# A hybrid encoder layer: order of the prologue and of the first output strip, row norms on GpSimd, recurrence in halves

### What does this kernel compute?

```python
x = layer_norm(x, ln_in_g, ln_in_b)
q, k, v, u = split(x @ w_in)                      # 512, 128, 128, 512 columns
a = window_attention(q, k, v, sinks)              # own chunk of 64 and two before
# h_t = A h_{t-1} + B u_t (complex, diagonal), y = Re(C h) + d * u
s = gelu(y); s = s * sigmoid(s @ w_glu + b_glu)
h = layer_norm(alpha * x + concat(a, s) @ w_out)
g, up = split(h @ w_gate_up)
y = layer_norm(alpha * h + (silu(g) * up) @ w_down)
```

### What does the change do?

- Strip 2's transposes come after the state tables; `cache_tr` and `state_tables` come after strip 1's projections. Chunk states of a strip are interleaved with the transposes of a later strip (`states_turning`).
- The norm of the rows of strips 2 to 5 is applied by GpSimd, not ScalarE. `expand_c` is done in two parts, at other places.
- Strip 4's chunk states and their rotation come before its attention, not after it. The attention of strip 4 has strip 5's u, k and v projections between its tiles (`FILL`), and VectorE does the recurrence in halves between the tiles' `norm`.
- For strips 4 to 7, scan and back rotation go in two halves of 8 of the 16 state columns; the first half has its own semaphore.
- In the loop (strips 5 to 8) one u projection is moved behind the gate matmuls and one transpose group is moved into the attention.

```diff
+FILL = ((0, 1), (2,), (3,), (8, 9))
@@ TensorE
-                        if s >= NPREV:
+                        if s > NPREV:
                             pe.wait_ge(at_ex, 2 * (row0(s) + TILES[s]))
                         elif s > 0:
                             pe.wait_ge(s_fr, s)
...
-                        pe.wait_ge(s_fr, s)
+                        pe.wait_ge(s_fr, s + 1 if s == NPREV else s)
...
-                        if ct == 0:
+                        if ct == 0 and s < SAMP:
+                            pe.wait_ge(h_half, s - NPREV + 1)
+                        if ct == (2 if s < SAMP else 0):
                             pe.wait_ge(h_rdy, s - NPREV + 1)
...
                         if s > NPREV:
                             mix(s - 1, m)
+                        else:
+                            proj(s + 1, FILL[m])
...
-                for s in range(3):
+                def states_turning(s, nxt):
+
+                    transposes("x", nxt, (0, 1))
+                    states(s, (0,))
+                    transposes("x", nxt, (2,))
+                    states(s, (1,))
+                    transposes("x", nxt, (3,))
+                    states(s, (2, 3))
+
+                for s in range(2):
                     transposes("x", s)
-                    if s == 2:
-                        cache_tr()
-                        state_tables()
                     proj(s, range(4))
-                states(0)
-                transposes("x", 3)
-                states(1)
+                cache_tr()
+                state_tables()
+                states_turning(0, 2)
+                proj(2, range(4))
+                states_turning(1, 3)
                 proj(3, range(6))
-                states(2)
-                transposes("x", 4)
-                proj(4, range(0, 5))
+                states_turning(2, 4)
+                proj(4, range(4))
+                conv_tables()
                 states(3)
-                proj(4, range(5, 10))
-                conv_tables()
-                for s in range(NPREV, NSTRIP):
+                proj(4, range(4, 10))
+                states_turning(4, 5)
+                attention(NPREV)
+                ssm_out(NPREV)
+                proj(5, (4, 5))
+                glu(NPREV, 0)
+                proj(5, (6,))
+                glu(NPREV, 1)
+                proj(5, (7,))
+                for s in range(NPREV + 1, NSTRIP):
@@ ScalarE
                     ev_tT("x", s)
-                    ln0(s + 1)
-                    if s == 2:
-                        ev_state_tables()
+                    if s == 0:
+                        ln0(1)
+                    if s == NPREV - 1:
+                        expand_c(0)
...
+                    if s == 1:
+                        ev_state_tables()
@@ VectorE
+                def scan_half(half):
+                    scan(8 * half * (NC + 1), (8 * half + 8) * (NC + 1), rho[:].rearrange("p j s -> p (j s)"))
+
+                def turn_half(s, half):
+
+                    js = slice(8 * half, 8 * half + 8)
                     for comp in range(2):
-                        tt(mslot(M, comp), mslot(G, comp), cosT[:], ALU.mult)
+                        tt(mslot(M, comp)[:, js], mslot(G, comp)[:, js], cosT[:, js], ALU.mult)
...
+                        ins = dv.tensor_tensor(out=Hb[:, js, comp, :], in0=mslot(M, comp)[:, js, 0:NC],
+                                               in1=mslot(G, 1 - comp)[:, js, 0:NC], op=op)
...
+                            ins.then_inc(h_rdy if half else h_half, 1)
...
                 cprod(Bbr, Bbi, 8, d_wb)
+                expand_b()
                 ln0(2)
-                expand_b()
                 ln0(3)
                 dv.wait_ge(d_xb, 4)
                 cprod(Cqr, Cqi, 9, d_wc)
-                ln0(4)
...
-                for s in range(NPREV):
-                    states_prev(s)
+                states_prev(0)
+                ln0(4)
+                states_prev(1)
+                states_prev(2)
                 ln0(5)
+                states_prev(3)
+                rotate(4)
+                norm(4, 0)
+                scan_half(0)
+                norm(4, 1)
+                turn_half(4, 0)
+                norm(4, 2)
+                scan_half(1)
+                norm(4, 3)
+                turn_half(4, 1)
+                carry(4)
+                y_skip(4)
+                ln0_stats(6)
+                cat_ssm(4)
+                ln0_means(6)
@@ GpSimd
                 ln0(2)
+                ln0_apply(2)
                 ln0(3)
+                expand_bm()
+                ln0_apply(3)
                 bias_rows()
-                expand_bm()
                 ln0(4)
-                pl.wait_ge(a_cm, 1)
-                wait_acc_written(pl, ("kmm", 3))
...
+                ln0_apply(4)
                 ln0(5)
...
+                ln0_apply(5)
+                pl.wait_ge(a_cm, 2)
+                wait_acc_written(pl, ("kmm", 3))
```

More of the change, by code:

```diff
@@ L47 @@
 TP_SEQ = []
-for _s in range(3):
-    TP_SEQ += [("x", _s, g) for g in range(4)]
+TP_SEQ += [("x", _s, g) for _s in range(2) for g in range(4)]
 TP_SEQ += [("cache",)] + [("wst", g) for g in range(8)]
-TP_SEQ += [("x", _s, g) for _s in (3, 4) for g in range(4)]
-for _s in range(4, NSTRIP):
+TP_SEQ += [("x", _s, g) for _s in range(2, 6) for g in range(4)]
+TP_SEQ += [("att", 4, m) for m in range(4)]
+for _s in range(5, NSTRIP):
     if _s > 5:
-        TP_SEQ += [("h", _s - 2, g) for g in range(4)]
-    TP_SEQ += [("att", _s, m) for m in range(min(3, TILES[_s]))]
+        TP_SEQ += [("h", _s - 2, g) for g in range(2)]
+    TP_SEQ += [("att", _s, 0)]
+    if _s > 5:
+        TP_SEQ += [("h", _s - 2, g) for g in (2, 3)]
+    TP_SEQ += [("att", _s, 1)]
     if _s + 1 < NSTRIP:
-        TP_SEQ += [("x", _s + 1, g) for g in range(4)] + [("att", _s, 3)]
+        TP_SEQ += [("x", _s + 1, 0), ("att", _s, 2)] + [("x", _s + 1, g) for g in (1, 2, 3)] + [("att", _s, 3)]
 TP_SEQ += [("h", _s, g) for _s in (SAMP - 1, SAMP) for g in range(4)]
@@ L80 @@
     ACC_SEQ += [(("proj", _s, n), "act") for n in range(len(proj_groups(_s)))]
-ACC_SEQ += [(("proj", 4, n), "act") for n in range(10)]
+ACC_SEQ += [(("proj", 4, n), "act") for n in range(4)]
 ACC_SEQ += [(("kmm", c), "act") for c in range(4)]
-for _s in range(4, NSTRIP):
+ACC_SEQ += [(("proj", 4, n), "act") for n in range(4, 10)]
+FILL = ((0, 1), (2,), (3,), (8, 9))
+for _m in range(4):
+    ACC_SEQ += [(("proj", 5, n), "act") for n in FILL[_m]]
+    ACC_SEQ += [(("pv", 4, _m, kv), "dve") for kv in range(2)]
+ACC_SEQ += [(("ssm", 4, c), "dve") for c in range(4)]
+ACC_SEQ += [(("proj", 5, n), "act") for n in (4, 5)] + [(("glu", 4, c), "act") for c in (0, 1)]
+ACC_SEQ += [(("proj", 5, 6), "act")] + [(("glu", 4, c), "act") for c in (2, 3)] + [(("proj", 5, 7), "act")]
+for _s in range(5, NSTRIP):
     for _m in range(4):
@@ L91 @@
         ACC_SEQ += [(k, "act") for k in kvo_groups(_s + 1)]
-        ACC_SEQ += [(("proj", _s + 1, n), "act") for n in U_GROUPS[:2]]
+        ACC_SEQ += [(("proj", _s + 1, 0), "act")]
     ACC_SEQ += [(("ssm", _s, c), "dve") for c in range(4)]
@@ L95 @@
         if _s + 1 < NSTRIP:
-            ACC_SEQ += [(("proj", _s + 1, U_GROUPS[2 + _h]), "act")]
+            ACC_SEQ += [(("proj", _s + 1, U_GROUPS[1 + _h]), "act")]
         ACC_SEQ += [(("glu", _s, c), "act") for c in (2 * _h, 2 * _h + 1)]
+    if _s + 1 < NSTRIP:
+        ACC_SEQ += [(("proj", _s + 1, U_GROUPS[3]), "act")]
 ACC_SEQ += [(("mix", SAMP, _m, h), "dve") for _m in range(2) for h in range(2)]
@@ L707, in attention @@
                             values(s, m)
+                        if 1 <= m < TILES[s]:
+                            attn_tr(s, m - 1)
                         if s > NPREV + 1 and m < 2:
                             transposes("h", s - 2, (2 * m, 2 * m + 1))
-                        if 1 <= m < TILES[s]:
-                            attn_tr(s, m - 1)
-                        if m == TILES[s] - 1 and s == SAMP:
+                        if m == TILES[s] - 1 and s in (NPREV, SAMP):
                             attn_tr(s, m)
-                    if s < SAMP:
-                        transposes("x", s + 1, (0, 1))
+                        if m == 2 and NPREV < s < SAMP:
+                            transposes("x", s + 1, (0,))
@@ L717, in _ @@
+                    if NPREV < s < SAMP:
+                        transposes("x", s + 1, (1, 2))
                 pe.wait_ge(id_in, 16)
-                for s in range(3):
+                def states_turning(s, nxt):
[6 more added lines that the diff above has]
+                for s in range(2):
@@ L737, in _ @@
                     if s + 1 < NSTRIP:
-                        transposes("x", s + 1, (2,))
-                    states(s, (1,))
-                    if s + 1 < NSTRIP:
                         transposes("x", s + 1, (3,))
-                    states(s, (2, 3))
+                    states(s, (1, 2, 3))
                     if s + 1 < NSTRIP:
@@ L752, in _ @@
```

(109 more changed lines are left out.)

18 lines of the change are left out of this document (8 added, 10 removed).

### What did one profiled run look like?

The page is one execution under the profiler, slowest core; times in us unless marked ns, Lnnn a source line. Parts: engine busy times, 40 slices in busy tenths (PEclk is TensorE's granted clock), DMA queues, the critical chain, the costliest instruction groups (busy, mean ns, idle before and its releaser), DMA issues. The chain is left out here.

```text
span 1150.8 us, 22570 instructions; the slowest of 8 cores (1136.1 to 1150.8 us)
## 1 busy us (share of the span) xinstructions
PE 953.4 (83%) x8708; PEld 539.0 (47%) x8708; DVE 519.8 (45%) x898; ACT 387.1 (34%) x573; POOL 254.1 (22%) x213
## 2 busy tenths in 40 slices
PE   1559895888887988785529889999999999999997
PEld 1237553544544535444205445544656534665543
DVE  6897735654654744646202113254213244223254
ACT  5575436253464463344303113111113111113120
POOL 2253004080142240412001002132002143001142
PEclk9866677899898997996759889999999999999999
DMA  9931006747228326533088985412654511664021
GB/s 214 232 82 44 34 1 115 176 83 167 87 39 196 94 39 161 121 103 99 37 210 153 205 163 143 96 55 95 161 129 106 133 55 67 157 144 98 14 73 73
DMA packets 175975, 128.22 MB, mean 111 GB/s; under 512 B 144960, under 2 KB 156992, under 8 KB 175360
## 3 DMA queue, kind: packets, MB, share of 16 engines
q1 hardware_dynamic: 166352, 103.95, 32.4%
q0 software_dynamic: 9520, 22.84, 14.0%
HBM read 125.54 MB, written 35.86 MB: 140 GB/s over the span
## 5 line engine op out<-in xcount | busy, mean ns | idle before, releaser
L1638 PE MATMUL d_gb<-d_hT,d_wgu 128*128 128x512 bf16 (+1 forms) x2112 | 353.9, 330 | 34.1 <-DMA d_wgu<-wgu_nat 19.0
L1638 PEld LDWEIGHTS d_gb<-d_hT,d_wgu 128*128 128x128 bf16 x2112 | 208.0, 99 | 180.2 <-issue 48.8
L1740 DVE TENSOR_TENSOR d_actT<-d_gb,d_sgq 128x512 bf16<-128x512 f32 (+1 forms) x132 | 73.4, 558 | 291.8 <-PE d_gb L1638 248.0
L1650 PE MATMUL d_gb<-d_wdn,d_actT 128*128 128x512 bf16 x792 | 173.6, 382 | 8.1 <-DVE d_z L1701 8.1
L1672 ACT ACTIVATE d_sgq<-d_gb 128x512 bf16<-128x512 f32 (+1 forms) x132 | 64.4, 490 | 265.0 <-PE d_gb L1638 256.7
L1650 PEld LDWEIGHTS d_gb<-d_wdn,d_actT 128*128 128x128 bf16 x792 | 77.7, 98 | 102.9 <-issue 11.8
L501 PE MATMUL ACC<-tT,w_inb 128*128 128x512 bf16 (+1 forms) x288 | 75.3, 422 | 27.9 <-ACT a_uprev L806 6.4
L1771 POOL TENSOR_TENSOR d_r1q<-d_r1q,d_B 128x1024 f32<-128x1024 f32 x18 | 42.3, 2348 | 235.0 <-DVE d_r1q L1692 235.0
L691 PE MATMUL ACC<-w_outb,catT 128*128 128x512 bf16 x288 | 72.9, 399 | 13.6 <-DVE catT L1312 6.8
L483 PE MATMUL TP<-identb,xb 128*128 128x128 bf16 x416 | 39.6, 258 | 48.1 <-ACT xb L767 34.8
L1680 ACT ACTIVATE d_z<-d_z,d_nmr,d_rstd 128x1024 f32<-128x1024 f32 x17 | 21.1, 1241 | 144.6 <-DVE d_nmr L1713 144.6
(11 more groups left out here) (190 smaller groups left out, 1197.2 us busy)
## 6 DMA issues: line engine op xcount, KB each, us to landing
d_wgu<-wgu_nat SPq DMA_DIRECT2D x132, 256.0 KB, 4.0
wgu_nat<-w_gate_up POOLq DMA_DIRECT2D x32, 352.0 KB, 6.4
z_sc<-xr SPq DMA_DIRECT2D x18, 512.0 KB, 9.0
d_r1q<-z_sc SPq DMA_DIRECT2D x18, 512.0 KB, 5.2
xt<-xprev SPq DMA_DIRECT2D x16, 512.0 KB, 18.6
xt<-xmain SPq DMA_DIRECT2D x16, 512.0 KB, 6.1
xr<-xmain SPq DMA_DIRECT2D x16, 512.0 KB, 4.6
y_main<-d_yo SPq DMA_DIRECT2D x16, 512.0 KB, 2.8
```

The source lines that it names most:

```text
L1638: ins = pe.matmul(gu_bank(u, g)[:, 0:cn], lhsT=wgu[b][:, kt, g * 128:(g + 1) * 128], rhs=hT[p % 2][:, kt, c0:c0 + cn], start=kt == 0, stop ...
L1650: ins = pe.matmul(gq[6 + h][:], lhsT=actT[:, j, n * 128:(n + 1) * 128], rhs=wdn[:, j, h * 512:(h + 1) * 512], start=j == 0, stop=j == NJ - 1)
L1740: dv.tensor_tensor(out=actT[:, j, c0:c0 + cn], in0=gu_bank(u, 1)[:, 0:cn], in1=sgq[u % 2][:, 0:cn], op=ALU.mult).then_inc(am, 1)
```

### How fast was the old version?

| | |
|---|---|
| median of 3 runs | 1153.11 us (1151.2 to 1261.12) |
| the profiled execution | 1152.33 us |
| its span, slowest of 8 cores | 1150.8 us (others from 1136.1) |
| TensorE busy | 953.4 us, 83% |
| VectorE / ScalarE / GpSimd busy | 519.8 / 387.1 / 254.1 us |
| span from 0 to 250 us: TensorE / VectorE / ScalarE busy | 170.6 / 170.3 / 127.5 us |

### What did the forecast say?

It took the front stage to be bound by TensorE waiting for inputs, with VectorE the longest chain behind it. Gains of 12 + 12 + 8.7 + 7 = 40 us, less about 7, gave 1120 us, range 1105 to 1136.

### Did it help?

Change in run time: -1.5%.

The changed kernel took 1137.48 us (median of 4 runs, 1136.43 to 1222.03). The kernel before took 1155.3 us (median of 4 runs, 1151.2 to 1261.12). In some executions the cores of one die run slower; the medians of this document count them, the ratios leave them out. The ratio is 0.9853, with a 95% interval of 0.9814 to 0.9892: 1.5% faster, some 17 us. The forecast was 1120 us with a range up to 1136 us, so the time lies outside it and the gain is half of what was forecast.

The account below looks back on a forecast made before the run.

Parts of the forecast that it names:

- VectorE's start at 87 us instead of 102.75: Prologue: with row norms on GpSimd and state tables one strip sooner, VectorE starts its recurrence near 87 us, not 102.75.
- the first scores at 167 us, 12 us sooner: First output strip: after VectorE's four strips, statistics, rotation and some 8 us waiting for TensorE, scores start 12 us sooner.
- The strip's states, done before the scores: First output strip: its states, which held TensorE from 199.46 to 211.50 us, are done by the first scores; another 12 us.
- The 8.7 us wait ahead of the second scores: First output strip's second tile: TensorE's 8.7 us wait goes, since the next strip's projections fill the attention.
- the 7.7 us waited for `Hb`: Output matmuls can begin after half the recurrence, taking most of TensorE's 7.7 us wait; 7 us in the sum.
- About 7 us were taken off for side effects: Deduction for C table expansion between ScalarE's evictions, GpSimd's norms beside VectorE's products, and filled attention tiles following ScalarE's order.
- The rival named: First output strip: TensorE waits for VectorE, giving back the reordering's 24 us and more later; 1158 us; slower had chance 0.03.

### Why was the prediction right about the sign and wrong about the size?

**The main cause of the gain** is the prologue, the work ahead of strip 4's output, and it needs three things together: the row norms on GpSimd, TensorE's new order (earlier tables, states between transposes), and strip 4's row statistics behind VectorE's first recurrence. With all of them the kernel took 1137.5 us against 1153 to 1155, and strip 4's output began 17.4 us sooner. With the norms put back on ScalarE it took 1148.3 us, and TensorE waited 15.1 us for evictions. With the norms alone moved in the old order it took 1160.1 us, slower than before. With the row statistics moved behind the recurrence as well, 1155.4 us. With only the row statistics moved back in the changed kernel, 1145.3 us (5 us more by the ratios). The parts do not add: each hides a wait that another one makes. Between the 1155.4 and the 1137.6 us lie TensorE's new order, the recurrence in halves (about 5 us) and the rest of the change. In the prologue alone, VectorE's rotation of strip 3 comes at 160.6 us in the one and at 148.9 us in the other. Which of tables and interleaved states brings these 12 us was not taken apart.

**VectorE's start at 87 us instead of 102.75: right, for reasons given only in part.** It was 86.84 us in the slowest core. The forecast named the moved norms and the earlier tables. The call of strip 4's row statistics counts as much: with it alone moved back ahead of the first recurrence, the start was 102.0 us (median). With the norms back on ScalarE, or with TensorE's order as before, it was 92 us.

**From that start the forecast summed VectorE's own work, added 8 us of waiting for TensorE and had the first scores at 167 us, 12 us sooner. This is the step that failed.** The first scores came 8 us later than before (medians 183.6 and 175.6 us; 187.2 us in the slowest core). The chain went over to TensorE soon after the start. VectorE waited 5.77 us for strip 2's states, 1.78 us for strip 3's and 16.62 us for strip 4's in that core: 24 us in place of 8. TensorE still had strip 4's other six projections to do (149.61 to 162 us), and then its states with the transposes of strip 5 (to 181.5 us, 8.5 us of it stalled). VectorE's time alone was summed, and TensorE's was a guess of 8 us. The trace of the kernel before spoke against it: there VectorE had waited 5.46 and 17.99 us for the states of strips 2 and 3.

**The strip's states, done before the scores, were counted as another 12 us: wrong as a term of its own.** They had to be done before the scores, and so stand in front of them. Moving work ahead of a point and also counting the point as sooner counts it twice when the engine that does the work is the one that sets the point. At the place where both kernels have the same work behind them but two projection groups, the start of strip 4's output, the lead was 17.4 us where the sum had about 33 (12 + 12 + 8.7).

**The 8.7 us wait ahead of the second scores was to go: it went, and nothing was won.** In its place came 5.7 us for the rotation, which must empty the banks before any score, and 5.7 us for norms queued between half scans. With strip 4 put back into its old order, and all else kept, the wait there was 2.2 us and the kernel took 1130.3 us, against 1137.6 for the changed kernel run again. The wait belonged to the old prologue and not to the order of the strip.

**The halves were to take most of the 7.7 us waited for `Hb`: the wait went, but less was won.** With the recurrence whole in strips 5 to 7 the kernel took 1142.9 us, 5 us more, and that stretch of the front stage 336.0 instead of 330.3 us. Against the kernel before (333.6 us) only 2 to 3 us are left: new waits of TensorE for `y` took some back (6.9 us in one core), and so did the loop's new order.

**About 7 us were taken off for side effects: too few, and the largest one was not named.** Stalls of TensorE in the front stage with nothing in the program to wait for rose by 8.6 us. They are waits for instruction blocks: each of the 63 longer than 0.8 us ended 0.7 to 1.6 us after such a block had landed. In strip 4's states, transfers at the same time make them longer. The reordering sent GpSimd's weight loads and four casts out just before the states. With these held until the states were done the kernel took 1131.5 us, 6 us less, and the stalls there fell from 4.25 to 1.3 us; 2 us of that gain are a wait for GpSimd's norm of strip 5, which the four casts had delayed. Why stalls elsewhere grew was not tested.

**The rival named (strip 4 as a chain of exponentials, norms and half scans, 1158 us)** described the strip rightly, but it costs some 7 us at most and the prologue outweighs it.

### What carries over to other kernels?

When a reordering takes waits from one engine, sum the path again on each of the other engines between two fixed points, and count an item once: as time before the point or as time after it. A helper engine that takes over bulk work makes its small results late too; find every consumer of these, and put them behind something that the consumer can do meanwhile. Before large transfers are issued earlier, look at what TensorE does then: here it stalled in strings of hundreds of small matmuls, and longer beside the transfers.

### What did the runs show of the hardware?

TensorE stalled up to 5.7 us inside strings of 32x64 matmuls, in strip 4's states of core 3 at the same instruction with and without the transfers, and longer with them. The queue that carries instructions moved 6 packets with 0.10 MB in the stretch from 140 to 200 us of core 3, about 16 KB each.

These stalls are late instruction blocks. All 63 stalls over 0.8 us in the front stage of the changed kernel (157 us in sum over eight cores) and all 41 of the kernel before (78 us) ended 0.7 to 1.6 us after a packet of 16384 bytes had landed on that queue. Counted along TensorE's matmuls, weight loads and waits in core 0 of the changed kernel, they stand at the 701st, 1979th, 3261st, 3517th, 6075th, 7355th, 7611th, 9147th, 9403rd and 11195th instruction: always a multiple of 256 apart, to within two.

The Trainium skill ("Runtime: NRT & Kernel Launch", Instruction fetch mechanics) says that instructions are refilled in blocks of 16 KiB and that the cost of crossing a block is mostly hidden. The trace agrees with the size; at these places the cost was not hidden.

GpSimd and VectorE slowed one another. Beside a small copy and a small subtraction on GpSimd, VectorE's pair of scans took 7.08 us, where the same pair took 4.54 us with GpSimd idle. The second scan of the pair began at 97.39 us and ended at 101.58 us, 2.2 us after GpSimd's subtraction had ended at 99.40 us; alone it takes 2.3 us. So it did not run slower, it waited. GpSimd's expansion of `Bm` took 14.01 us beside VectorE's products in the changed kernel and 9.06 us in the kernel before, where VectorE's products ended before it did; the changed kernel's lines on its slowest core:

```profile
70.64 14.01 POOL L1525 TENSOR_SCALAR a_Bm<-a_q,a_emask 128x256 bf16<-128x256 f32 x4
84.64 6.57 POOL L1499 TENSOR_SCALAR xb<-xt,rstd,nmr 128x1024 bf16<-128x1024 f32 x4
```

The rotation, which reads one of its two inputs from PSUM, kept its 2.36 us while GpSimd applied norms. The Trainium skill ("SBUF — State Buffer", SBUF: two separate sides) says that a VectorE instruction with two SBUF inputs and a GpSimd instruction that reads SBUF exclude one another on a shared port. The trace agrees: the scan, with two SBUF inputs, was held up and the rotation was not.
